# Expert weights through a ring of tiles: a matrix in one 2 MB transfer, where two of 1 MB brought its halves

## The chip, the cores and the metric

The kernel runs on 1 core of a Trainium2 chip (trn2). The metric is the device time of one execution in microseconds; lower is better. One profiled execution supplies the page and the trace from which everything below is read.

## What is computed

The reference is one inference step of a hybrid backbone with four layers. Each layer has a token mixer (pooling in layers 0 and 3, attention in layer 1, Fourier mixing in layer 2) and then a mixture of 16 experts in 4 groups of 4. 128 context tokens and 128 latent tokens of width 1024 go through it, in float32. What the change touches is the experts:

```
def moe(h, router_w, router_b, w_gate, w_up, w_down):
    ...
    g = jnp.einsum('bnd,edf->bnef', h, w_gate)
    u = jnp.einsum('bnd,edf->bnef', h, w_up)
    a = jax.nn.silu(g) * u * gates[..., None].astype(h.dtype)
    return jnp.einsum('bnef,efd->bnd', a, w_down)
```

Every expert has three matrices: gate and up (1024 x 512 each) and down (512 x 1024). Each is 2 MB in float32, so a layer's experts are 48 matrices, 96 MB, and the four layers read 384 MB of them.

## The kernel before

**The ring.** All large weights come through one ring of 12 slots in SBUF (`ring`, line 177). A slot is 128 partitions x 2048 floats, 8 KB a partition, 1 MB in all; what fills a slot is called a unit. SyncE (SP) issues every load of the ring, in one fixed order (`before_experts` and `group`, lines 398 to 422). Unit `u` goes to slot `u % 12`. Before it issues unit `u`, SP waits until unit `u - 12` has been used up (`used`, line 159; the semaphore `s_used` counts units in order). TensorE (PE) in its turn waits for a slot's own semaphore before the first matmul that reads it (`unit`, line 1152), and adds to `s_used` at the last matmul that reads it.

**The order of units.** The table `GROUP_UNITS` (line 68) holds the 24 units of a group of four experts. The blocks come in the order gate and up of expert 0, gate and up of 1, down of 0, gate and up of 2, down of 1, gate and up of 3, down of 2, down of 3. A gate-and-up block is four units: first half of gate, first half of up, second half of gate, second half of up. A down block is two. Ahead of each layer's experts come the units of its mixer and of the conditioning (`BEFORE_EXPERTS`, line 59); the pooling weights are one unit, in packets of 256 floats.

**What PE does in a group** (lines 1596 to 1623): it gathers the tokens of the four experts (`gather`, four pieces), and then per expert multiplies by gate and up together, into two halves of one bank (`gate_up(e, 0)` reads the first halves of both matrices, `gate_up(e, 1)` the second), transposes the result (`turn`), multiplies by down (`down(e)`) and adds into the sums (`combine`). The calls of neighbouring experts are interleaved, so that ScalarE and VectorE have time for what lies between them:

```
                    gate_up(2, 1)
                    down(1)
                    gate_up(3, 0)
                    turn(2)
                    gate_up(3, 1)
                    down(2)
                    turn(3)
                    combine(1, it8)
                    down(3)
```

The mixers and the router of the next layer need the sums of all groups, so that the end of a layer's last group starts the next layer. `s_used` rises by one for each of gate and up at the end of `gate_up(e, 0)`, and again at the end of `gate_up(e, 1)` (lines 1535 and 1536), and by one at each half of `down` (line 1583). ScalarE and VectorE wait on `s_used` too, for the end of the second half (lines 689 and 1098).

Of the kernel before, what the change touches and what calls it, by code (L numbers as in the profile page):

```python
# [14 lines left out]
P = 128  # L15
# [26 lines left out]
RING = 12  # L42
# [7 lines left out]
def ada_units(t):  # L50
    return [("ada", t, b) for b in range(ADA_UNITS)]


def matrix_units(name, c):
# [5 lines left out]
    ada_units(0) + [("pool", 0, 0)] + ada_units(1) + ada_units(2) + ada_units(3),  # L60
# [4 lines left out]
    [("pool", 1, 0)] + ada_units(11),  # L65
# [5 lines left out]
    for kind, h in ([("gate", 0), ("up", 0), ("gate", 1), ("up", 1)] if block == "gu" else [("dn", 0), ("dn", 1)])  # L71
# [7 lines left out]
for _l in range(DEPTH):  # L79
    FIRST_OF_LAYER.append(_n)  # L80
    for _u in BEFORE_EXPERTS[_l]:
        UNIT_AT[_u] = _n
        _n += 1
    EXPERTS_AT.append(_n)
    _n += LAYER_UNITS

# [67 lines left out]
def landed(u, l, base):  # L154

    return base * 32 + (16 * (u // RING + 1) - 128 * l)


def used(u, l, base):

    return base * NU + (u + 1 - LAYER_UNITS * l)


def build(nc, x_prompt, x_sample, cache_k, cache_v, c, c_ctx, ada_w, ada_b, norm1_g, norm2_g, pool_w,
# [4 lines left out]
    with ctx:  # L169
# [221 lines left out]
        def _(sp):  # L391
# [6 lines left out]
            def before_experts(l, base):  # L398
                for n, (kind, a, b) in enumerate(BEFORE_EXPERTS[l]):
                    u = FIRST_OF_LAYER[l] + n  # L400
                    if u >= RING:
                        sp.wait_ge(s_used, used(u - RING, l, base))
                    if kind == "ada":
                        t = a % THIRDS
                        load(u, ada_w[a // THIRDS, b * P:(b + 1) * P, t * UNIT:(t + 1) * UNIT])
                    elif kind == "pool":
                        sp.dma_start(ring[:, u % RING, :].rearrange("p (g b d) -> p g b d", g=4, b=2),
                                     pool_w[a].rearrange("g (b p) d -> p g b d", p=P)).then_inc(s_slot[u % RING], 16)
                    else:
                        w = {"qkv": attn_wqkv, "wo": attn_wo, "four": fourier_w}[kind][0]  # L410
                        load_wide(u, w.rearrange("(b p) n -> p b n", p=P)[:, 4 * b:4 * b + 4, a * 512:(a + 1) * 512])

            def group(l, base, k):
                it = sp.snap(base + k)
                e0 = sp.snap((k & (NG - 1)) * GROUP)
                for v, (kind, e, h) in enumerate(GROUP_UNITS):
                    u = EXPERTS_AT[l] + v
                    sp.wait_ge(s_used, used(u - RING, l, it))
                    sp.sem_inc(s_issue, 1)
                    w = {"gate": moe_w_gate, "up": moe_w_up, "dn": moe_w_down}[kind]  # L420
                    flat = w[l, e0 + e, :, :].rearrange("(p b) n -> p (b n)", p=P)
                    load(u, flat[:, h * UNIT:(h + 1) * UNIT])
# [332 lines left out]
        def _(v):  # L755
# [94 lines left out]
            def mixer_pool(l):  # L850
# [3 lines left out]
                v.wait_ge(s_used, used(UNIT_AT[("pool", j, 0)], l, bases[l]))  # L854
# [296 lines left out]
        def _(pe):  # L1151
            def unit(u, l, base):
                pe.wait_ge(s_slot[u % RING], landed(u, l, base))
                return ring[:, u % RING, :]
# [56 lines left out]
            def mixer_pool(l, base):  # L1211
# [3 lines left out]
                w = unit(UNIT_AT[("pool", j, 0)], l, base).rearrange("p (g b d) -> p g b d", g=4, b=2)  # L1215
                for g in range(4):
                    for s in range(NSEQ):
                        for b in range(2):
                            mm = pe.matmul(ps[:, B_ACC + g, s * 256:(s + 1) * 256], hT[:, 2 * g + b, s * SEQ:(s + 1) * SEQ],  # L1219
                                           w[:, g, b, :], start=(b == 0), stop=(b == 1))  # L1220
                    mm.then_inc(s_used if g == 3 else s_z, 1)
# [246 lines left out]
            for l in range(DEPTH):  # L1468
# [33 lines left out]
                def group(it, g, first):  # L1502
# [18 lines left out]
                    def gate_up(e, h):  # L1521
# [13 lines left out]
                        mg.then_inc(s_used, 1)  # L1535
                        mu.then_inc(s_used, 1)
# [124 lines left out]
```

## Time and profile before

| | |
|---|---|
| median of 3 runs | 1437.86 us (1434.03 to 1440.68) |
| the profiled execution's own time | 1434.42 us |
| its span, first to last instruction | 1432.6 us |
| PE busy | 1312.0 us, 92% of the span |
| DMA | 535.19 MB, 374 GB/s over the span |
| DMA packets | 87257, of them 25760 under 8 KB |
| granted TensorE clock, mean | 0.963 of full speed |

An engine's busy time is the time in which it had an instruction under way. DMA shares are means over the core's 16 DMA engines. The experts of the four layers lie at about 107 to 344, 588 to 816, 916 to 1145 and 1195 to 1424 us of the span.

### The profile page before, as it was taken

What the parts mean: (1) busy time and instruction counts of PE and PEld (TensorE: products, weight loads), DVE (VectorE), ACT (ScalarE), POOL (GpSimd) and SP (SyncE); (2) the same over time, 40 slices, a digit from 0 to 9 for tenths busy, and PEclk for the clock granted to TensorE, in tenths of its full rate; (3) what the DMA queues carried; (4) which work ended last, traced back from release to release, by engine and by line L of the source; (5) the groups of instructions that cost most, each with busy time, mean ns of one, the idle gap of its engine ahead of it and who ended that gap; (6) DMA issues with size and microseconds to landing.
All of it is one profiled execution on the core that took longest, in us unless ns stands there. A gap on an engine that the chain in (4) does not pass through costs nothing.

```text
span 1432.6 us, 18807 instructions
## 1 busy us (share of the span) xinstructions
PE 1312.0 (92%) x6833; PEld 619.3 (43%) x6833; DVE 389.1 (27%) x827; ACT 333.0 (23%) x678; POOL 38.9 (3%) x76
## 2 busy tenths in 40 slices
PE   3889999997999778999999899999999889999996
PEld 1444434334774343534434335534434345444342
DVE  1341222223011442331222311422222343312224
ACT  2222212123010221322212321312212243212122
POOL 3010000000000000000000000000000000000000
PEclk8879999998999889899999999999999989999998
DMA  9999999999968793499999993799999988999995
GB/s 375 420 418 420 421 421 422 422 422 407 333 249 349 305 400 129 168 414 420 422 422 422 421 397 145 294 398 420 421 422 422 416 358 312 412 422 422 422 422 236
DMA packets 87257, 535.19 MB, mean 374 GB/s; under 512 B 11192, under 2 KB 13336, under 8 KB 25760
## 3 DMA queue, kind: packets, MB, share of 16 engines
q1 hardware_dynamic: 82336, 527.47, 90.4%
q0 software_dynamic: 3120, 5.23, 1.1%
q10 hardware_dynamic: 1744, 1.73, 0.4%
q8 instruction: 36, 0.59, 0.2%
q14 instruction: 21, 0.17, 0.0%
HBM read 532.26 MB, written 2.12 MB: 373 GB/s over the span
## 4 chain that ended last, share of the span: by engine, by line
PE 79%; DMA 10%; DVE 6%; ACT 2%; issue 2%; SPq 0%; DVEq 0%; ACTq 0%
PE ps L1531 27%; PE ps L1580 13%; DMA ring<-in_moe_w_up_dram 9%; PE ps L1163 6%; PE ps L1516 5%; PE ps L1269 4%; PE ps L1243 4%; PE ps L1592 3%; PE ps L1282 2%; PE ps L1554 2%; DMA ring<-in_ada_w_dram 2%; PE ps L1565 1%; PE ps L1182 1%; PE ps L1219 1%; PE ps L1547 1%
## 5 line engine op out<-in xcount | busy, mean ns | idle before, releaser
L1531 PE MATMUL ps<-ring,xg 128*64 128x512 f32 x1024 | 466.9, 599 | 9.1 <-DMA ring<-in_moe_w_up_dram 8.9
L1533 PE MATMUL ps<-ring,xg 128*64 128x512 f32 x1024 | 467.1, 599 | 0.0
L1531 PEld LDWEIGHTS ps<-ring,xg 128*64 128x64 f32 x1024 | 132.3, 137 | 266.3 <-issue 258.3
L1580 PE MATMUL ps<-ring,act 128*64 128x512 f32 x1024 | 231.5, 593 | 6.2 <-DVE act L1092 6.1
L1101 DVE SCALAR_TENSOR_TENSOR gb<-ps,gslot,g2x 128x512 f32<-128x512 f32 x128 | 90.2, 746 | 356.5 <-PE ps L1580 356.5
L1580 PEld LDWEIGHTS ps<-ring,act 128*64 128x64 f32 x1024 | 76.0, 137 | 146.3 <-issue 131.3
L1533 PEld LDWEIGHTS ps<-ring,xg 128*64 128x64 f32 x1024 | 132.2, 137 | 0.0
L703 ACT ACTIVATE y_hi<-gb 128x512 fp32r<-128x512 f32 x128 | 77.2, 627 | 196.2 <-DVE gb L1101 117.9
L1163 PE MATMUL ps<-ring,cact 128*32 128x512 f32 x768 | 96.6, 643 | 18.1 <-ACT cact L526 5.6
L690 ACT ACTIVATE gu<-ps 128x512 f32<-128x512 f32 x64 | 38.2, 597 | 225.5 <-PE ps L1533 225.5
L1110 DVE TENSOR_TENSOR y_lo<-gb,y_hi 128x512 fp32r<-128x512 f32 x128 | 84.6, 691 | 17.5 <-ACT y_hi L703 16.4
L695 ACT ACTIVATE sg<-ps 128x256 f32<-128x256 f32 x64 | 24.6, 384 | 205.0 <-PE ps L1565 205.0
L686 ACT ACTIVATE xg<-ps 128x512 f32<-128x512 f32 x64 | 38.2, 597 | 118.7 <-PE ps L1516 118.6
L1592 PE MATMUL ps<-y_hi,onehotT 64*128 64x512 f32 x256 | 57.5, 446 | 6.1 <-DVE y_lo L1110 6.1
L1113 DVE COPY gslot<-ps 128x4 f32<-128x4 f32 x16 | 2.6, 162 | 207.6 <-PE ps L1554 207.6
L1163 PEld LDWEIGHTS ps<-ring,cact 128*32 128x32 f32 x768 | 23.2, 117 | 80.6 <-issue 59.3
L1269 PE MATMUL ps<-hT,ring 128*128 128x256 f32 x256 | 56.2, 380 | 1.8 <-DVE hT L810 1.8
L1516 PE MATMUL ps<-onehot,h_hi 128*128 128x256 f32 x256 | 55.0, 296 | 0.5 <-DVE amul L842 0.5
L1092 DVE TENSOR_TENSOR act<-sg,ps 128x256 f32<-128x256 f32 x64 | 26.8, 419 | 104.9 <-ACT sg L695 104.9
L1269 PEld LDWEIGHTS ps<-hT,ring 128*128 128x128 f32 x256 | 48.3, 190 | 10.2 <-issue 3.8
L1516 PE MATMUL ps<-onehot,h_lo 128*128 128x256 f32 x256 | 51.4, 282 | 0.0
L1592 PE MATMUL ps<-y_lo,onehotT 64*128 64x512 f32 x256 | 50.6, 392 | 0.0
(195 smaller groups left out, 1151.4 us busy)
## 6 DMA issues: line engine op xcount, KB each, us to landing
ring<-in_moe_w_gate_dram SPq DMA_DIRECT2D x128, 1024.0 KB, 16.9
ring<-in_moe_w_up_dram SPq DMA_DIRECT2D x128, 1024.0 KB, 18.4
ring<-in_moe_w_down_dram SPq DMA_DIRECT2D x128, 1024.0 KB, 18.4
ring<-in_ada_w_dram SPq DMA_DIRECT2D x96, 1024.0 KB, 16.8
ring<-in_attn_wqkv_dram SPq DMA_DIRECT2D x12, 1024.0 KB, 14.4
ring<-in_attn_wo_dram SPq DMA_DIRECT2D x4, 1024.0 KB, 11.3
ring<-in_fourier_w_dram SPq DMA_DIRECT2D x4, 1024.0 KB, 19.8
ring<-in_pool_w_dram SPq DMA_DIRECT2D x2, 1024.0 KB, 25.0
```

The lines of the kernel that those rows point to most:

```text
L686: nc.scalar.activation(xg[:, 2 * j:2 * j + 2, :, :].rearrange("p b e s -> p (b e s)"), ps[:, (B_G, B_T)[j % 2], :], ACT.Copy).then_inc(s_x ...
L703: nc.scalar.activation(y_hi[:, s, :], y[:, s, :], ACT.Copy).then_inc(s_yh, 1)
L1101: v.scalar_tensor_tensor(y[:, s, :], ps[:, B_Y, :], gslot[:, e:e + 1], g2x[:, s, :], ALU.mult, ALU.mult).then_inc(s_yf, 1)
L1110: v.tensor_tensor(y_lo[:, s, :], y[:, s, :], y_hi[:, s, :].bitcast(F32), ALU.subtract).then_inc(s_y, 1)
L1163: mm = pe.matmul(ps[32 * j:32 * (j + 1), B_ADA, :], cact[:, i, :], w[:, j * 512:(j + 1) * 512], start=(i == 0), stop=(i == ADA_UNITS - 1))
L1243: mm = pe.matmul(ps[:, banks[2 * cc + s], :], src[:, 4 * h + b, s * SEQ:(s + 1) * SEQ], w[:, b * 512:(b + 1) * 512], start=(h == 0 and b = ...
L1269: mm = pe.matmul(ps[:, job_bank(i + n), d * T:(d + 1) * T], w[b // 4][:, at:at + P], hT[:, b, :], start=(b == 0), stop=(b == DB - 1))
L1516: mm = pe.matmul(ps[:, (B_G, B_T)[j % 2], d * 256:(d + 1) * 256], h[:, s, b * P:(b + 1) * P], onehot[:, s, :, 0:SLOTS], start=(n2 == 0), s ...
L1531: mg = pe.matmul(ps[0:SLOTS, B_GU, :], xg[:, b, e, :], wg[:, i * F:(i + 1) * F], start=(b == 0), stop=(b == DB - 1))
L1533: mu = pe.matmul(ps[SLOTS:P, B_GU, :], xg[:, b, e, :], wu[:, i * F:(i + 1) * F], start=(b == 0), stop=(b == DB - 1))
L1580: mm = pe.matmul(ps[r * SLOTS:(r + 1) * SLOTS, B_Y, :], act[:, j, :], w[:, i * D + r * HALF:i * D + (r + 1) * HALF], start=(j == 0), stop= ...
L1592: mm = pe.matmul(ps[:, B_ACC + 2 * s + r, :], onehotT[part, e, s * SEQ:(s + 1) * SEQ], of[part, s, :], start=False, stop=False, skip_group ...
```

## The change

A matrix of an expert now comes in one transfer of 2 MB, 16 KB a partition, into two slots side by side. The table lists a block as both halves of gate and then both halves of up. SP walks it in steps of two, waits until both slots are free (`used(u + 1 - RING, ...)`) and counts the landing on the even slot's semaphore alone. PE waits for that semaphore of the whole matrix (`told`) before either half. `gate_up` releases nothing after the first half and all four slots after the second; `down` releases slot by slot as before. So that the experts start on an even slot, the pooling weights are split into two units that fill half a slot each. Loads ahead of the experts are otherwise the same; `ODD_LANDED` gives the count that an odd slot's semaphore has when such a load has landed.

```diff
 GROUP_UNITS = [
     (kind, e, h)
     for block, e in (("gu", 0), ("gu", 1), ("dn", 0), ("gu", 2), ("dn", 1), ("gu", 3), ("dn", 2), ("dn", 3))
-    for kind, h in ([("gate", 0), ("up", 0), ("gate", 1), ("up", 1)] if block == "gu" else [("dn", 0), ("dn", 1)])
+    for kind, h in ([("gate", 0), ("gate", 1), ("up", 0), ("up", 1)] if block == "gu" else [("dn", 0), ("dn", 1)])
 ]
...
+ODD_LANDED = {u: 16 * sum(1 for o in UNIT_AT.values() if o % RING == u % RING and o <= u) for u in UNIT_AT.values() if u % 2}
+
+
+def of_experts(u):
+    return any(at <= u < at + LAYER_UNITS for at in EXPERTS_AT)
...
 def landed(u, l, base):
 
+    if u in ODD_LANDED:
+        return ODD_LANDED[u]
     return base * 32 + (16 * (u // RING + 1) - 128 * l)
...
             def group(l, base, k):
                 it = sp.snap(base + k)
                 e0 = sp.snap((k & (NG - 1)) * GROUP)
-                for v, (kind, e, h) in enumerate(GROUP_UNITS):
+                for v in range(0, NU, 2):
+                    kind, e, _ = GROUP_UNITS[v]
                     u = EXPERTS_AT[l] + v
-                    sp.wait_ge(s_used, used(u - RING, l, it))
+                    at = u % RING
+                    sp.wait_ge(s_used, used(u + 1 - RING, l, it))
                     sp.sem_inc(s_issue, 1)
                     w = {"gate": moe_w_gate, "up": moe_w_up, "dn": moe_w_down}[kind]
-                    flat = w[l, e0 + e, :, :].rearrange("(p b) n -> p (b n)", p=P)
-                    load(u, flat[:, h * UNIT:(h + 1) * UNIT])
+                    sp.dma_start(ring[:, at:at + 2, :].rearrange("p a n -> p (a n)"),
+                                 w[l, e0 + e, :, :].rearrange("(p b) n -> p (b n)", p=P)).then_inc(s_slot[at], 16)
...
             def unit(u, l, base):
-                pe.wait_ge(s_slot[u % RING], landed(u, l, base))
+                told = u - u % 2 if of_experts(u) else u
+                pe.wait_ge(s_slot[told % RING], landed(told, l, base))
                 return ring[:, u % RING, :]
...
-                        mg.then_inc(s_used, 1)
-                        mu.then_inc(s_used, 1)
+                        if h == 1:
+                            mg.then_inc(s_used, 2)
+                            mu.then_inc(s_used, 2)
```

The rest of the diff is the pooling weights: two entries in `BEFORE_EXPERTS`, a transfer of two channel groups each, two waits in `mixer_pool` on PE, and `s_used` raised by two at its end.

SP's order, in the group loop of layer 0, from the gate and up of expert 1 on (`REGISTER_ALU` and `ISA` are the loop's address and semaphore arithmetic). Before:

```order
L393 DMA ring<-in_moe_w_gate_dram 128x2048
L418 REGISTER_ALU
L393 DMA ring<-in_moe_w_up_dram 128x2048 [waits s_used]
L418 REGISTER_ALU
L393 ISA [waits s_used]
L393 DMA ring<-in_moe_w_gate_dram 128x2048
L418 REGISTER_ALU
L393 DMA ring<-in_moe_w_up_dram 128x2048 [waits s_used]
L418 REGISTER_ALU
L393 DMA ring<-in_moe_w_down_dram 128x2048 [waits s_used]
L418 REGISTER_ALU
L393 DMA ring<-in_moe_w_down_dram 128x2048 [waits s_used]
```

Now:

```order
L433 ISA [waits s_used]
L433 DMA ring<-in_moe_w_gate_dram 128x4096
L430 REGISTER_ALU
L433 DMA ring<-in_moe_w_up_dram 128x4096 [waits s_used]
L430 REGISTER_ALU
L433 DMA ring<-in_moe_w_down_dram 128x4096 [waits s_used]
```

Six loads with a wait for a slot each have become three with a wait for two slots each. The order of the matrices is the same.

PE's order around the two halves of expert 3's gate and up (`s_slotN` are the slots' landings, `s_guc` and `s_prod` work of ScalarE and VectorE; the many matmuls of a half differ in nothing but their operands and are left out after the second). Before:

```order
L1531 MATMUL ps<-ring,xg 64x512 [waits s_slot2,s_slot1,s_guc]
L1533 MATMUL ps<-ring,xg 64x512
L1565 MATMUL ps<-const,gu 128x128 [waits s_prod,s_guc]
L1565 MATMUL ps<-const,gu 128x128 x3
L1531 MATMUL ps<-ring,xg 64x512 [waits s_slot4,s_slot3]
L1533 MATMUL ps<-ring,xg 64x512
```

Now:

```order
L1548 MATMUL ps<-ring,xg 64x512 [waits s_slot4,s_slot2,s_guc]
L1550 MATMUL ps<-ring,xg 64x512
L1583 MATMUL ps<-const,gu 128x128 [waits s_prod,s_guc]
L1583 MATMUL ps<-const,gu 128x128 x3
L1548 MATMUL ps<-ring,xg 64x512 [waits s_slot4,s_slot2]
L1550 MATMUL ps<-ring,xg 64x512
```

The first half now waits for the landing of both whole matrices (slots 2 and 4 stand for the pairs 2, 3 and 4, 5); the second half's wait names the same two and is met by then. Nothing else on PE has another place.

## Rows read from the trace of the kernel before

**Rows 1.** the page: 40 slices of the span (tenths busy of the DMA engines, GB/s).

```profile
DMA  9999999999968793499999993799999988999995
GB/s 375 420 418 420 421 421 422 422 422 407 333 249 349 305 400 129 168 414 420 422 422 422 421 397 145 294 398 420 421 422 422 416 358 312 412 422 422 422 422 236
```

**Rows 2.** the page: the chain that ended last, by engine.

```profile
PE 79%; DMA 10%; DVE 6%; ACT 2%; issue 2%; SPq 0%; DVEq 0%; ACTq 0%
```

**Rows 3.** the page: costliest groups of instructions (busy, mean ns, idle before them).

```profile
L1531 PE MATMUL ps<-ring,xg 128*64 128x512 f32 x1024 | 466.9, 599 | 9.1 <-DMA ring<-in_moe_w_up_dram 8.9
```

**Rows 4.** the page: SP's queue (packets, MB, share); an issue (KB, median us to landing).

```profile
q1 hardware_dynamic: 82336, 527.47, 90.4%
...
ring<-in_moe_w_gate_dram SPq DMA_DIRECT2D x128, 1024.0 KB, 16.9
```

**Rows 5.** timeline of PE (start us, us), layer 1: expert 3 of two groups.

```profile
625.36 0.59 PE L1531 MATMUL ps<-ring,xg 128*64 128x512 f32 x1
...
629.48 0.64 PE L1531 MATMUL ps<-ring,xg 128*64 128x512 f32 x1
...
638.68 3.65 PE L1580 MATMUL ps<-ring,act 128*64 128x512 f32 x16 [0.41 <-DVE act L1092]
...
695.18 3.66 PE L1580 MATMUL ps<-ring,act 128*64 128x512 f32 x16 [0.41 <-DVE act L1092]
```

**Rows 6.** timeline of PE, layer 0, expert 3: waits for the up matrix's halves.

```profile
207.43 0.61 PE L1531 MATMUL ps<-ring,xg 128*64 128x512 f32 x1 [0.72 <-DMA ring<-in_moe_w_up_dram]
...
262.10 0.61 PE L1531 MATMUL ps<-ring,xg 128*64 128x512 f32 x1 [2.13 <-DMA ring<-in_moe_w_up_dram]
...
267.08 0.61 PE L1531 MATMUL ps<-ring,xg 128*64 128x512 f32 x1 [0.74 <-DMA ring<-in_moe_w_up_dram]
```

**Rows 7.** timeline of PE, layer 0, last group, expert 3.

```profile
321.75 0.82 PE L1531 MATMUL ps<-ring,xg 128*64 128x512 f32 x1 [2.14 <-DMA ring<-in_moe_w_up_dram]
...
322.36 1.06 PE L1531 MATMUL ps<-ring,xg 128*64 128x512 f32 x1
...
327.62 0.64 PE L1531 MATMUL ps<-ring,xg 128*64 128x512 f32 x1
```

**Rows 8.** timeline of PE, last waits of layers 1, 2 and 3.

```profile
799.63 0.64 PE L1531 MATMUL ps<-ring,xg 128*64 128x512 f32 x1 [0.58 <-DMA ring<-in_moe_w_up_dram]
...
1128.04 0.61 PE L1531 MATMUL ps<-ring,xg 128*64 128x512 f32 x1 [0.72 <-DMA ring<-in_moe_w_up_dram]
...
1406.98 0.61 PE L1531 MATMUL ps<-ring,xg 128*64 128x512 f32 x1 [0.73 <-DMA ring<-in_moe_w_up_dram]
```

**Rows 9.** timeline of PE, layer 1, first group: ends of gate_up's halves.

```profile
593.71 0.51 PE L1516 MATMUL ps<-onehot,h_hi 128*128 128x256 f32 x2
...
599.40 1.09 PE L1547 MATMUL ps<-const,onehot 128*128 128x128 f32 x8
...
609.76 3.60 PE L1580 MATMUL ps<-ring,act 128*64 128x512 f32 x16
```

**Rows 10.** timeline of SP's DMA issues, layer 1: qkv weights, and the experts' restart.

```profile
368.28 4.01 SPq L396 DMA_DIRECT2D ring<-in_attn_wqkv_dram  x4
...
594.01 0.33 SPq L393 DMA_DIRECT2D ring<-in_moe_w_gate_dram  x1
```

**Rows 11.** windows: busy us (x) of PE, PEld, DVE, ACT, POOL; clock, DMA share, GB/s.

```profile
374.00:382.00 8.00, 8.00 (x39) 7.03 (x38) 0.00 (x0) 0.60 (x1) 0.00 (x0) 1.00 1.04 386
1000.00:1100.00 100.00, 99.19 (x534) 44.32 (x532) 24.49 (x41) 22.14 (x41) 0.00 (x0) 1.00 1.01 422
594.00:600.00 6.00, 6.00 (x37) 3.34 (x37) 0.00 (x0) 1.65 (x3) 0.00 (x0) 1.00 0.84 309
600.00:606.00 6.00, 6.00 (x40) 3.46 (x39) 1.49 (x3) 1.18 (x3) 0.00 (x0) 1.00 1.00 378
606.00:612.00 6.00, 6.00 (x32) 2.12 (x31) 0.42 (x1) 0.98 (x2) 0.00 (x0) 1.00 0.85 313
612.00:618.00 6.00, 6.00 (x34) 2.36 (x32) 2.92 (x5) 1.65 (x3) 0.00 (x0) 1.00 0.98 367
```

More of the change, by code:

```diff
@@ L59 @@
 BEFORE_EXPERTS = [
-    ada_units(0) + [("pool", 0, 0)] + ada_units(1) + ada_units(2) + ada_units(3),
+    ada_units(0) + matrix_units("pool", 0) + ada_units(1) + ada_units(2) + ada_units(3),
     matrix_units("qkv", 0) + ada_units(4)[:4] + matrix_units("qkv", 1) + ada_units(4)[4:] + matrix_units("qkv", 2)
@@ L64 @@
     ada_units(9) + matrix_units("four", 0) + ada_units(10)[:4] + matrix_units("four", 1) + ada_units(10)[4:],
-    [("pool", 1, 0)] + ada_units(11),
+    matrix_units("pool", 1) + ada_units(11),
 ]
@@ L406, in before_experts @@
                     elif kind == "pool":
-                        sp.dma_start(ring[:, u % RING, :].rearrange("p (g b d) -> p g b d", g=4, b=2),
-                                     pool_w[a].rearrange("g (b p) d -> p g b d", p=P)).then_inc(s_slot[u % RING], 16)
+                        sp.dma_start(ring[:, u % RING, 0:UNIT // 2].rearrange("p (g b d) -> p g b d", g=2, b=2),
+                                     pool_w[a, 2 * b:2 * b + 2].rearrange("g (b p) d -> p g b d", p=P)).then_inc(s_slot[u % RING], 16)
                     else:
@@ L853, in mixer_pool @@
                 v.tensor_copy(ztok[:, 1, :, :].rearrange("p s n -> p (s n)"), ps[:, B_ACC + 1, :]).then_inc(s_zd, 1)
-                v.wait_ge(s_used, used(UNIT_AT[("pool", j, 0)], l, bases[l]))
+                v.wait_ge(s_used, used(UNIT_AT[("pool", j, 1)], l, bases[l]))
                 v.tensor_copy(ztok[:, 3, :, :].rearrange("p s n -> p (s n)"), ps[:, B_ACC + 3, :]).then_inc(s_zd, 1)
@@ L1214, in mixer_pool @@
                 sums_out(l)
-                w = unit(UNIT_AT[("pool", j, 0)], l, base).rearrange("p (g b d) -> p g b d", g=4, b=2)
                 for g in range(4):
+                    if g % 2 == 0:
+                        w = unit(UNIT_AT[("pool", j, g // 2)], l, base)[:, 0:UNIT // 2].rearrange("p (g b d) -> p g b d", g=2, b=2)
                     for s in range(NSEQ):
@@ L1219, in mixer_pool @@
                             mm = pe.matmul(ps[:, B_ACC + g, s * 256:(s + 1) * 256], hT[:, 2 * g + b, s * SEQ:(s + 1) * SEQ],
-                                           w[:, g, b, :], start=(b == 0), stop=(b == 1))
-                    mm.then_inc(s_used if g == 3 else s_z, 1)
+                                           w[:, g % 2, b, :], start=(b == 0), stop=(b == 1))
+                    if g < 3:
+                        mm.then_inc(s_z, 1)
+                    else:
+                        mm.then_inc(s_used, 2)
             def pool_tokens(l):
```

## The prediction

> **What bounds the kernel now.** I read the slices of the page first. DMA moves 420 to 422 GB/s in slice after slice and falls off only where mixers run [rows 1]; that is its ceiling here (422 over 100 us of experts) [rows 11]. The chain of waits names PE for 79% and DMA for 10% [rows 2]. Both are right: in layer 1, `down(3)` of two groups starts 56.50 us apart with no wait for a transfer [rows 5], which is PE's pace, while the same landing in two groups of layer 0 lies 267.08 - 207.43 = 59.65 us apart [rows 6], which is DMA's pace. A group is 24 units of 1 MB, so a unit takes 59.65 / 24 = **2.485 us** in the queue and PE could use one every 2.354 us.
>
> DMA therefore falls 3.15 us behind in each group, and the ring's 12 units, full when a layer's experts begin, just cover that: in layers 1, 2 and 3 PE first waits in the last group, at `gate_up(3, 1)`, for 0.58, 0.72 and 0.73 us [rows 8]. Layer 0 never has a full ring and waits for DMA in three groups [rows 6, 7]. All of PE's waiting for up matrices is 8.9 us [rows 3]. So the end of every layer's experts hangs on one event, the landing of expert 3's up matrix in the last group, and on what PE still has to do behind it.
>
> **The change, part by part**, against the profiled execution's own time, 1434.42 us. The median of the three runs is 3.4 us above that; the last step adds it.
>
> *1. PE needs the whole matrix.* Before, `gate_up(3, 0)` ran while the second halves were still on their way, and only `gate_up(3, 1)` waited for the landing. Now both halves wait for it. The first half and the transposes between take 629.48 - 625.36 = **4.12 us** [rows 5], and they move behind the landing, in each of four layers. Down of expert 3 lands 4 units later, 9.9 us, and `down(3)` starts 13.3 us after `gate_up(3, 0)` [rows 5], so it doesn't become the later one.
>
> *2. The ring is refilled later.* In layers 1 to 3 DMA stands still when the experts begin, with 12 units landed. Before, the first two slots came free at 593.71 us [rows 9], and SP issued 0.3 us later [rows 10]. Now the first four come free at the end of `gate_up(0, 1)`, 599.40 [rows 9]. That isn't 5.7 us lost, since DMA ran with pauses before: the four windows from 594 to 618 us carried (309 + 378 + 313 + 367) GB/s x 6 us = 8.20 MB [rows 11], which at 422 GB/s is 19.4 us, as if it had run without a pause from 598.6 on. A restart costs about 6 - 309 x 6 / 422 = 1.6 us (first window). With the change: 599.4 + 0.3 + 1.6 = 601.3; the four units then last until 611.1, the next four slots come free at 609.76 [rows 9] and their data would start at 611.7, a second pause of 0.6. So it is as if from 601.9, **3.3 us later**. In layer 0 nothing restarts: transfers wait in the queue there (the median landing is 16.9 us after the issue [rows 4], while the transfer itself takes 2.5), so 5.7 us less lead leaves the engines supplied. Nor do they run dry later: while PE holds the four slots of a gate and up (twice 4.1 us at most), eight others, 20 us of transfers, are landed or queued.
>
> *3. Each byte may come faster.* No row shows packets of 16 KB, so the price is bounded by two others. Four qkv loads, 2 KB a packet, issued at 368.28 [rows 10], ran at 386 GB/s; the experts, 8 KB a packet, run at 422 [rows 11]. Per unit that is 2.717 against 2.485 us, 0.232 us for 24 more packets on each of 16 engines, 9.65 ns a packet. A unit has 8 packets on each engine now and the equivalent of 4 after: 0.039 us less, **2.446 us** (429 GB/s), if a row of 16 KB travels as one packet. The other end is nothing, if it is cut at 8 KB. Longer packets were not slower in either pair of rows, so a loss is left out. I take the first end, since rows of 8 KB are not cut now: 480 transfers of 128 rows, 20 of 512, 2 of 1024, 4 of 128 and 16 closing packets for each of the 506 make 82336, which is what SP's queue counted [rows 4]. Up to the deciding landing 92 units come in this way in layer 0 (3.6 us earlier) and 80 after the restart in each other layer (3.1 us). The per-transfer cost, if the 0.08 us above 435 GB/s is one, would halve too and give the same.
> The Trainium skill's "DMA: Bandwidth & Descriptors", section "Where 436 GB/s comes from", puts the fabric's ceiling at 435 GB/s; no run here shows it, the 422 lies below it. By it a unit could at best take 2.41 us, and the sum below would come to about +4 us in place of +16.
>
> *4. TensorE's clock.* After a wait of 2.14 us the last group of layer 0 ran its first half at 1.06 us a matmul for 0.59, the lower of the two clock levels, and the second half began 5.87 us after the first in place of 4.12, 1.75 more [rows 7]; after 2.13 us in the group before nothing fell [rows 6]. PE will now meet waits of about this length once a group. Those inside a layer are swallowed by the next wait; the last of a layer is not. I take half, 0.9 us a layer (ends: 0 and 1.75).
>
> *Edits at nothing:* 192 fewer issues on SP, which waits for slots most of the time; were it late, each would cost 0.33 us [rows 10]. The two half-filled pooling units take one slot more ahead of layer 0's experts, behind the same queue, and were long landed in layer 3. The waits of ScalarE and VectorE on `s_used` fall at the same matmul as before.
>
> **Sum.** Layer 0: the deciding landing would have been at 267.08 + 59.65 = 326.7; minus 3.6, plus 4.12, plus 0.9 is 328.1 for the second half, which began at 327.62 [rows 7]: +0.5. Layers 1 to 3: +3.3 - 3.1 + 4.1 + 0.9 = +5.2 each. Together **+16.1 us, 1450.5** in the profiled execution's terms, **1454** for the median. Late next is still expert 3's up matrix, as before.
>
> **The rivals.**
> *A, no faster bytes:* the row is cut again, or 422 is a limit that packets have no part in, so that the change's one gain isn't there. Then layer 0 gives +4.1 and the others +8.3: +29.0, a median of 1467 (1463 to 1470 with no clock falls or all). For it: the plateau is flat and the 2 KB rows are also farther apart in HBM, which may be what slows them.
> *B, just enough:* bytes come at about 435 GB/s: near +4, a median of 1441.
> *C, faster than before:* PE never waits. All terms scale with what a unit saves, s: 29.0 - 332 s is zero at s = 0.087 us, **2.398 us a unit, 437 GB/s**. Beyond that the change gains. At 2.354 us the waits of layer 0 (three groups, 3 x 3.15) and of the others (2.0) go: about -11, a median of 1426. Against it: no stretch of the experts is above 422. The Trainium skill's "DMA: Bandwidth & Descriptors", section "Measured", shows 16 MB moving at 425 GB/s and 1 MB at 341, and its fit charges a transfer 2.0 us besides its bytes; if that were paid in the queue, half as many transfers would save 1 us a unit and bring C about. The trace speaks against: a queued 1 MB takes 2.485 us in all.
>
> **How the numbers follow.** The forecast gets 0.55, A 0.25, B 0.12, C 0.08. About 0.5%, 7.2 us, is what a measurement here can tell from no change. Faster is C, 0.08. Same is B and a little of the forecast, 0.16. The rest, 0.76, is slower. The forecast's own range is 1448 to 1465: the clock to both ends (3.5 us either way) and the restart between 2.6 us, without the second pause, and 5.7, without credit for the old pauses. The whole range, 1441 to 1469, takes in B's time and nearly all of A.
>
> **What would show it.** Right: windows of the experts at about 429 GB/s; in layers 1 to 3 the first issue about 5.5 us later, measured from the layer's first gather; PE's waits for DMA at `gate_up(3, 0)`, some 2 us once a group from the second or third on, none at `gate_up(3, 1)`; 82336 packets of SP's queue become some 54700 (384 x 128 rows halved, 16 closing packets fewer for 190 transfers). Wrong: 422 GB/s still (A); no PE wait in layers 1 to 3 (C); DMA pauses inside a layer after its second group, which no step here has; waits at `down`.

## The result, and the profile after

| | before | the change |
|---|---|---|
| median | 1436.01 us (4 runs) | 1455.64 us (4 runs, 1451.42 to 1458.69) |
| ratio | | 1.013, interval 1.0089 to 1.017 |
| profiled execution, span | 1434.42, 1432.6 us | 1453.43, 1451.7 us |

The change is slower, by 1.3%. The page after it: slices of the span (tenths busy of the DMA engines, GB/s), SP's queue, the chain that ended last, and the group of gate matmuls (busy, mean ns, idle before them).

```profile
DMA  9999999999967893499999974699999966999994
GB/s 376 420 422 426 428 427 428 429 428 372 346 219 319 338 359 134 171 429 428 427 429 429 415 280 192 267 417 427 429 428 428 416 273 265 425 429 428 427 430 186
...
q1 hardware_dynamic: 54720, 527.45, 87.8%
...
PE 73%; DMA 16%; DVE 6%; issue 2%; ACT 2%; SPq 1%; DVEq 0%; ACTq 0%
...
L1548 PE MATMUL ps<-ring,xg 128*64 128x512 f32 x1024 | 472.4, 605 | 19.4 <-DMA ring<-in_moe_w_up_dram 19.3
```

The bytes did come faster: the plateau of 420 to 422 GB/s [rows 1] is now one of 427 to 429, with a third of the packets gone. And yet more of the chain is DMA, 16% where it was 10% [rows 2]. The last row is where the time went. TensorE waits 19.3 us for up matrices in place of 8.9 [rows 3], 10.4 more, and its gate matmuls, which read the same data, take 472.4 us in place of 466.9, 5.5 more: the clock fell behind four of the waits (after 263.49, 741.81, 1134.06 and 1363.10 us), where before it fell behind one, and a fall costs 1.75 us [rows 7]. That is 15.9 us of the 19.1 by which the span grew.

The timeline of TensorE after (start us, us; in brackets the wait and what ended it): all waits of layers 0 and 1, and the last ones of layers 2 and 3.

```profile
146.02 0.61 PE L1548 MATMUL ps<-ring,xg 128*64 128x512 f32 x1 [2.30 <-DMA ring<-in_moe_w_up_dram]
204.74 0.61 PE L1548 MATMUL ps<-ring,xg 128*64 128x512 f32 x1 [2.27 <-DMA ring<-in_moe_w_up_dram]
263.49 0.61 PE L1548 MATMUL ps<-ring,xg 128*64 128x512 f32 x1 [2.04 <-DMA ring<-in_moe_w_up_dram]
322.26 0.61 PE L1548 MATMUL ps<-ring,xg 128*64 128x512 f32 x1 [0.35 <-DMA ring<-in_moe_w_up_dram]
...
683.06 0.64 PE L1548 MATMUL ps<-ring,xg 128*64 128x512 f32 x1 [0.67 <-DMA ring<-in_moe_w_up_dram]
741.81 0.74 PE L1548 MATMUL ps<-ring,xg 128*64 128x512 f32 x1 [2.04 <-DMA ring<-in_moe_w_up_dram]
800.55 0.64 PE L1548 MATMUL ps<-ring,xg 128*64 128x512 f32 x1 [0.32 <-DMA ring<-in_moe_w_up_dram]
...
1134.06 0.61 PE L1548 MATMUL ps<-ring,xg 128*64 128x512 f32 x1 [2.08 <-DMA ring<-in_moe_w_up_dram]
...
1421.83 0.61 PE L1548 MATMUL ps<-ring,xg 128*64 128x512 f32 x1 [0.29 <-DMA ring<-in_moe_w_up_dram]
```

Every wait now stands once a group at `gate_up(3, 0)`; in layer 1 waits began only in the last group [rows 8] and now begin in the second. The waits lie 58.72 to 58.77 us apart, which is a group of 24 units in the queue: 58.75 / 24 = 2.448 us a unit, where it was 2.485 [rows 6]. Where a wait is only 0.3 us, the clock had fallen a group earlier, so that TensorE came later to the same landing.

The restart of the transfers in layer 1, SP's issues and the windows after them (as in rows 10 and 11):

```profile
599.98 0.33 SPq L433 DMA_DIRECT2D ring<-in_moe_w_up_dram  x1
...
610.55 0.33 SPq L433 DMA_DIRECT2D ring<-in_moe_w_gate_dram  x1
```

```profile
600.00:606.00 6.00, 6.00 (x40) 3.51 (x38) 1.49 (x3) 1.54 (x3) 0.00 (x0) 1.00 0.86 319
606.00:612.00 6.00, 6.00 (x32) 2.34 (x32) 0.42 (x1) 0.98 (x2) 0.00 (x0) 1.00 1.00 404
612.00:618.00 6.00, 6.00 (x32) 2.15 (x28) 2.76 (x4) 1.48 (x3) 0.00 (x0) 1.00 0.93 380
1000.00:1100.00 100.00, 96.13 (x500) 40.09 (x496) 26.18 (x42) 20.94 (x38) 0.00 (x0) 1.00 1.01 428
```

The first transfer starts at 599.98, where it was 594.01 [rows 10]; the layer itself began 0.37 us later (588.31 for 587.94), so 5.6 of these 6 us are the change's.

For the experiments I use one more measure, read from each kernel's timeline: from a layer's first gather to the start of its last `down(3)`. In us, by layer:

| kernel | 0 | 1 | 2 | 3 |
|---|---|---|---|---|
| before | 229.3 | 220.9 | 221.2 | 221.4 |
| the change | 229.7 | 225.6 | 227.7 | 226.75 |
| whole wait alone | 235.1 | 225.55 | 225.5 | 225.2 |
| late release alone | 229.6 | 224.0 | 225.5 | 224.7 |
| both, 1 MB transfers | 235.7 | 230.1 | 231.4 | 230.2 |

The change adds 0.4, 4.7, 6.5 and 5.35 us here, 16.9 in all. The other 2.2 of the span's 19.1 lie in the mixers between, whose length differs from run to run (layer 1's was 250.8 to 256.1 us over the kernels of this study, nothing in its code having been changed but the ring's loads).

### The profile page after: what moved, and what is told of

It is laid out like the page before. It is cut to its first block, busy times and chain, and to the rows that moved or that the text cites. A ratio compares the mean times of both kernels' runs of the same rounds, so it can differ in the third digit from the quotient of the medians.

```text
span 1451.7 us, 17979 instructions
## 1 busy us (share of the span) xinstructions
PE 1321.7 (91%) x6833; PEld 619.4 (43%) x6833; DVE 389.0 (27%) x827; ACT 332.8 (23%) x678; POOL 38.8 (3%) x76
## 3 DMA queue, kind: packets, MB, share of 16 engines
q1 hardware_dynamic: 54720, 527.45, 87.8%
## 4 chain that ended last, share of the span: by engine, by line
PE 73%; DMA 16%; DVE 6%; issue 2%; ACT 2%; SPq 1%; DVEq 0%; ACTq 0%
PE ps L1548 25%; DMA ring<-in_moe_w_up_dram 14%; PE ps L1598 9%; PE ps L1176 6%; PE ps L1533 5%; PE ps L1286 4%; PE ps L1260 4%; PE ps L1610 3%; PE ps L1299 2%; PE ps L1572 2%; DMA ring<-in_ada_w_dram 2%; PE ps L1583 1%; PE ps L1233 1%; PE ps L1195 1%; PE ps L1404 1%
## 5 line engine op out<-in xcount | busy, mean ns | idle before, releaser
L1548 PE MATMUL ps<-ring,xg 128*64 128x512 f32 x1024 | 472.4, 605 | 19.4 <-DMA ring<-in_moe_w_up_dram 19.3
L1550 PE MATMUL ps<-ring,xg 128*64 128x512 f32 x1024 | 472.7, 605 | 0.0
L1598 PE MATMUL ps<-ring,act 128*64 128x512 f32 x1024 | 231.4, 593 | 6.1 <-DVE act L1104 6.0
## 6 DMA issues: line engine op xcount, KB each, us to landing
ring<-in_ada_w_dram SPq DMA_DIRECT2D x96, 1024.0 KB, 14.7
ring<-in_fourier_w_dram SPq DMA_DIRECT2D x4, 1024.0 KB, 14.7
```

Of the source, the lines that this page charges most:

```text
L1548: mg = pe.matmul(ps[0:SLOTS, B_GU, :], xg[:, b, e, :], wg[:, i * F:(i + 1) * F], start=(b == 0), stop=(b == DB - 1))
L1550: mu = pe.matmul(ps[SLOTS:P, B_GU, :], xg[:, b, e, :], wu[:, i * F:(i + 1) * F], start=(b == 0), stop=(b == DB - 1))
L1598: mm = pe.matmul(ps[r * SLOTS:(r + 1) * SLOTS, B_Y, :], act[:, j, :], w[:, i * D + r * HALF:i * D + (r + 1) * HALF], start=(j == 0), stop= ...
```

## The experiments

Ratios are to the kernel before on the same chip in the same series of runs. Its median was 1439.24 us beside experiments 1 to 3 and the adjacent partitions of 4, 1435.51 beside the two rows of 8 KB of 4 and experiments 5 and 6, 1437.01 beside the alternate partitions of 4 and experiment 7, and 1437.89 beside experiment 8.

**1. The whole wait alone** (into the kernel before: 1 MB transfers and releases by halves stay, TensorE waits for both halves of a matrix first).

```diff
-                        wg, wu = unit(ug, l, it), unit(uu, l, it)
+                        for hh in range(h, 2):
+                            wg, wu = unit(at + AT_IN_GROUP[("gate", e, hh)], l, it), unit(at + AT_IN_GROUP[("up", e, hh)], l, it)
+                        wg, wu = ring[:, ug % RING, :], ring[:, uu % RING, :]
...
-                            w = unit(at + AT_IN_GROUP[("dn", e, h)], l, it)
+                            for hh in range(h, 2):
+                                unit(at + AT_IN_GROUP[("dn", e, hh)], l, it)
+                            w = ring[:, (at + AT_IN_GROUP[("dn", e, h)]) % RING, :]
```

> The kernel before, with one edit: PE waits for both halves of gate and of up before the first half of gate_up, and for both halves of down before its first; transfers stay at 1 MB, slots are released half by half. Theory (the end of a layer's experts hangs on the landing of the last up matrix, and 4.1 us of work move behind it): +4.1 us in each of four layers, with the clock's 0 to 1.75 us on top, in all +16 to +20 us, 1451 to 1456; the landings themselves (GB/s, first issue) as before. Rival (the ring's lead hides which half is waited for): no change, within 5 us of before.

1458.98 us, ratio 1.0136 (1.0099 to 1.0174). Layers 1 to 3 grew by 4.6, 4.3 and 3.8 us, on average 4.2 against the 4.12 that was worked out; layer 0 grew by 5.8, and behind its last wait the clock fell. Its last waits in layers 0 and 1:

```profile
325.65 0.61 PE L1533 MATMUL ps<-ring,xg 128*64 128x512 f32 x1 [2.53 <-DMA ring<-in_moe_w_up_dram]
...
808.98 0.64 PE L1533 MATMUL ps<-ring,xg 128*64 128x512 f32 x1 [2.42 <-DMA ring<-in_moe_w_up_dram]
```

Nothing else was changed, so the wait for whole matrices alone costs as much as the whole change.

**2. The late release alone** (into the kernel before).

```diff
-                        mg.then_inc(s_used, 1)
-                        mu.then_inc(s_used, 1)
+                        if h == 1:
+                            mg.then_inc(s_used, 2)
+                            mu.then_inc(s_used, 2)
```

> The kernel before, with one edit: gate_up gives its four slots back together after the second half; transfers stay at 1 MB and PE waits half by half. Theory (the refill of the ring starts 3.3 us later in layers 1 to 3, and DMA never catches up): +10 us, about 1445, PE's last wait in layers 1 to 3 about 4 us where it was 0.6 to 0.7, layer 0 unchanged. Rival (5.7 us of lead lost at the first release count in full): +17 us. Rival (DMA's pauses before hid it): no change.

1448.69 us, ratio 1.0071 (1.0043 to 1.0099). Layer 0 is unmoved, layers 1 to 3 grew by 3.1, 4.3 and 3.3 us, on average 3.6. In layer 1 the last group waits at both halves now, where it waited for 0.58 us at the second alone [rows 8]:

```profile
795.64 0.61 PE L1531 MATMUL ps<-ring,xg 128*64 128x512 f32 x1 [2.20 <-DMA ring<-in_moe_w_up_dram]
800.55 0.64 PE L1531 MATMUL ps<-ring,xg 128*64 128x512 f32 x1 [0.67 <-DMA ring<-in_moe_w_up_dram]
```

**3. Both costs without the gain** (the change, with a matrix in two transfers of 1 MB and 8 KB rows).

```diff
-                    sp.dma_start(ring[:, at:at + 2, :].rearrange("p a n -> p (a n)"),
-                                 w[l, e0 + e, :, :].rearrange("(p b) n -> p (b n)", p=P)).then_inc(s_slot[at], 16)
+                    flat = w[l, e0 + e, :, :].rearrange("(p b) n -> p (b n)", p=P)
+                    for h in range(2):
+                        load(u + h, flat[:, h * UNIT:(h + 1) * UNIT])
...
```

The rest makes TensorE wait for both transfers of a matrix.

> The changed kernel with its transfers cut in two again: the same order, waits and releases as the change, but 1 MB a transfer in rows of 8 KB. Theory (longer packets are the one gain of the change): the experts at 422 GB/s as before, about +27 to +29 us against before, 1461 to 1465, so 9 to 11 us slower than the change. Rival (the size of transfers had no part): as the change, +19 us.

1464.36 us, ratio 1.0184 (1.0147 to 1.022). The plateau is back, and the deciding landing of layer 0 is later than the change's 322.26:

```profile
325.96 0.74 PE L1550 MATMUL ps<-ring,xg 128*64 128x512 f32 x1 [2.53 <-DMA ring<-in_moe_w_up_dram]
```

```profile
1000.00:1100.00 100.00, 94.68 (x484) 38.81 (x485) 25.05 (x42) 19.13 (x35) 0.00 (x0) 1.00 1.01 421
```

325.96 - 322.26 = 3.7 us is what the faster bytes are worth in layer 0. This is Rival A's kernel: 25.1 us above before, where A gave 29, and 5.5 above the change, where 9 to 11 were expected. The four stretches are 17.6 us longer than the change's. The clock fell behind the last wait in all four layers here and in one of the change's, three falls of 1.75 us; without them 12.4 us are left for the faster bytes, where the prediction had 3.6 + 3 x 3.1 = 12.9. Less the same three falls the stretches are 29.3 us above before, which is about the 18.5 of experiment 1 and the 11.0 of experiment 2 together.

**4. Is it the packet or the transfer?** Three kernels were meant to tell whether a row of 16 KB or a transfer of 2 MB saves the time. The first names the destination and the source as two rows of 8 KB a partition, in one transfer.

```diff
-                    sp.dma_start(ring[:, at:at + 2, :].rearrange("p a n -> p (a n)"),
-                                 w[l, e0 + e, :, :].rearrange("(p b) n -> p (b n)", p=P)).then_inc(s_slot[at], 16)
+                    sp.dma_start(ring[:, at:at + 2, :],
+                                 w[l, e0 + e, :, :].rearrange("(p b) n -> p (b n)", p=P).rearrange("p (a n) -> p a n", a=2)).then_inc(s_slot[at], 16)
```

> The changed kernel with the 16 KB of a partition written as two rows of 8 KB in one transfer of 2 MB. If that gives packets of 8 KB (some 79300 on SP's queue for 54720), theory (the cost lies on a packet): 422 to 423 GB/s in the experts and the time of the cut transfers, +25 to +28 us against before. Rival (the cost lies on a transfer): 428 GB/s and the time of the change, +17 to +20 us. If the packets stay at 16 KB it is the change again, and tells nothing apart.

SP's queue has 54720 packets, as with the change: rows that touch on both sides travelled as one packet. So it was the change once more, 1452.05 us, ratio 1.0111 (1.0071 to 1.015), and told nothing apart.

The other two keep rows of 16 KB and halve the transfer, by partitions. In the first, each of a matrix's two transfers fills 64 adjacent partitions; in the second, every other partition. TensorE waits for both transfers.

```diff
...
+                    flat = w[l, e0 + e, :, :].rearrange("(p b) n -> p (b n)", p=P)
+                    for h in range(2):
+                        part = slice(h * 64, (h + 1) * 64)
+                        sp.dma_start(ring[part, at:at + 2, :].rearrange("p a n -> p (a n)"), flat[part, :]).then_inc(s_slot[at + h], 16)
...
```

```diff
-                        part = slice(h * 64, (h + 1) * 64)
+                        part = slice(h, P, 2)
```

> The changed kernel with each matrix in two transfers of 64 partitions x 16 KB: as many transfers as before, but rows of 16 KB. Theory (the cost lies on a packet, 9.65 ns): 428 GB/s and 54720 + 192 x 16 = 57800 packets, the time of the change, +17 to +21 us against before. Rival (the cost lies on a transfer): 422 GB/s and +27 to +29 us.

> The run of 64 partitions a transfer again, but each of the two transfers of a matrix takes every second partition (0, 2, 4, ... and 1, 3, 5, ...) in place of the lower and the upper 64: 16 KB rows, 1 MB transfers, 57,700 packets or so. Theory A (the half rate of 217 GB/s came from the 64 partitions lying side by side, and the cost that the change saves lies on the packet): 426 to 429 GB/s in the window from 1000 to 1100 us, and the time of the change, 15 to 20 us above the kernel before. Theory B (side by side, but the saved cost lies on the transfer): 421 to 423 GB/s and 25 to 29 us above, as the change with 1 MB transfers of 8 KB rows. Theory C (64 rows in one transfer halve the rate wherever they lie): 217 GB/s and some 2240 us.

SP's queue and the window of the kernel with adjacent partitions:

```profile
q1 hardware_dynamic: 57792, 527.47, 95.2%
```

```profile
1000.00:1100.00 100.00, 56.48 (x256) 23.71 (x252) 13.65 (x22) 11.13 (x20) 0.00 (x0) 0.79 1.01 217
```

and of the one with alternate partitions:

```profile
q1 hardware_dynamic: 57792, 527.47, 88.2%
```

```profile
1000.00:1100.00 100.00, 95.89 (x500) 40.50 (x498) 26.15 (x42) 20.97 (x38) 0.00 (x0) 1.00 1.01 428
```

The first was a miss of both theories: 2248.32 us, ratio 1.5626 (1.5565 to 1.5688), at 217 GB/s, half the rate with the same packets and the engines as busy (share 1.01). The second answers the question: 1452.97 us, ratio 1.0126 (1.0083 to 1.0169), 428 GB/s. Transfers of 1 MB with rows of 16 KB are as fast as transfers of 2 MB, those of 1 MB with rows of 8 KB are not. The time is saved by the row of 16 KB, which travels as one packet; that the number of transfers has a part in it doesn't show. Whether what counts is a cost of each packet or the longer piece that is read from HBM at once, no run here tells: in all of them the two go together.

The Trainium skill's "SBUF — State Buffer", section "Door 1: The DMA port swizzle (why `[64,N]` ≈ `[32,N]`)", says that partitions 0 to 63 reach 8 of the 16 ports through which DMA writes, and puts their asymptote at 218 GB/s; the trace agrees with 217. By its table every other partition reaches all 16, and 428 agrees with that too. Its section "Can I just issue two DMAs to hit both halves?" says that only a transfer spanning all 128 partitions does; 428 GB/s with 64 of them speaks against it.

**5. Halves where it decides** (the change, with gate and up of expert 3 in halves again, in the old order and released by halves; then of experts 0 and 3).

```diff
+SPLIT = (3,)
...
+                    if kind != "dn" and e in SPLIT:
+                        for i in (v, v + 1):
+                            name, _, h = GROUP_UNITS[i]
+                            sp.wait_ge(s_used, used(EXPERTS_AT[l] + i - RING, l, it))
...
+                            sp.dma_start(ring[:, (EXPERTS_AT[l] + i) % RING, :], flat[:, h * UNIT:(h + 1) * UNIT]).then_inc(done, 16)
...
-                        if h == 1:
+                        if e in SPLIT:
+                            mg.then_inc(s_used, 1)
+                            mu.then_inc(s_used, 1)
+                        elif h == 1:
```

> The changed kernel, but gate and up of each group's expert 3 (4 of 24 units) come in halves of 1 MB again, are waited for half by half and released half by half. Theory: the 4.1 us behind the deciding landing go in all four layers, five sixths of the faster bytes stay: layer 0 about -3 us against before, layers 1 to 3 +0.7 each from the later refill, in all within 4 us of before and 16 to 20 us below the change; waits only at the second half of expert 3. Rival (the refill, or the later release, is what costs): 10 us or more above before.

> As the run with halves for expert 3, and gate and up of expert 0 in halves too, so that the first slots of a layer come free where they did before. Theory: the refill starts as before, two thirds of the faster bytes stay (0.026 us a unit): layer 0 about -2.4 us, layers 1 to 3 lose their last waits of 0.6 to 0.7, in all -3 to -6 us, 1430 to 1434 where before is 1436. Rival (mixed sizes cost at each step between them): not below before.

Expert 3 alone: 1442.27 us, ratio 1.0041 (1.0022 to 1.0061). Most of the loss is gone, less than expected, and the last wait of each layer has moved to `gate_up(2, 0)`; in layers 0 and 1:

```profile
308.02 0.61 PE L1565 MATMUL ps<-ring,xg 128*64 128x512 f32 x1 [1.24 <-DMA ring<-in_moe_w_up_dram]
...
782.37 0.61 PE L1565 MATMUL ps<-ring,xg 128*64 128x512 f32 x1 [1.15 <-DMA ring<-in_moe_w_up_dram]
```

I had overlooked that expert 2's whole up is nearly as late: it lands 6 units before expert 3's, 14.7 us, and TensorE needs it 12.2 us before (613.19 and 625.36 in the trace of before). So only some 2.5 of the 4.1 us come back before the next wait binds; the four stretches together came out 9.2 us shorter than the change's, 2.3 a layer. TensorE also waits at `gate_up(0, 0)` of later groups, for 0.7 to 1.1 us.

Experts 0 and 3: 1448.28 us, ratio 1.0078 (1.0047 to 1.0108), a plain miss. The refill, which it was to mend, began earlier but brought no more. SP's first three issues in layer 1, whose first gather starts at 587.46, and a window between the last two:

```profile
593.48 0.33 SPq L446 DMA_DIRECT2D ring<-in_moe_w_up_dram  x1
599.17 0.33 SPq L446 DMA_DIRECT2D ring<-in_moe_w_down_dram  x1
609.69 0.33 SPq L441 DMA_DIRECT2D ring<-in_moe_w_gate_dram  x1
```

```profile
606.00:612.00 6.00, 6.00 (x30) 2.01 (x28) 0.42 (x1) 0.88 (x2) 0.00 (x0) 1.00 0.26 52
```

The first issue stands 6.0 us behind the first gather, where it stood 6.1 before, but the third, expert 3's gate, 22.2 us behind, as with the change (610.55 - 588.31) and with expert 3 alone. It goes to a slot of expert 1, and those are still released four at once; meanwhile the engines run dry, at 52 GB/s. In the kernel of experiment 6, which has expert 1 in halves too, it stands 18.1 us behind (607.01 - 588.95). In the 100 us from 5 us behind the first gather on, this kernel moved 387 GB/s, the one with expert 3 alone 388 and the change 389, where before moved 398 and the kernel of experiment 6 moves 401. So halves for expert 0 without expert 1 gain nothing at the refill. Of the 7.1 us by which its span exceeds that of expert 3 alone, 1.8 lie in the four stretches; the rest lies outside the experts, and its cause stays open.

**6. Only the downs whole** (gate and up all in halves: `SPLIT = (0, 1, 2, 3)`).

> The changed kernel with all gate and up matrices in halves of 1 MB as before; only the down matrices, whose landing nothing hangs on, come whole. Theory: one third of the faster bytes (0.013 us a unit), no later refill, nothing behind the deciding landing: layer 0 -1.2 us, the others up to -0.7 each, in all -1 to -4 us. Rival (down waits whole and becomes the later landing): +3.6 us a layer, +14.

1439.82 us, ratio 1.0025 (1.0006 to 1.0044). The forecast of a gain was wrong; `down(2)` waits for its whole matrix in every group of layer 0 and in the last of each other layer:

```profile
330.35 3.65 PE L1618 MATMUL ps<-ring,act 128*64 128x512 f32 x16 [1.24 <-DMA ring<-in_moe_w_down_dram]
...
804.84 3.65 PE L1618 MATMUL ps<-ring,act 128*64 128x512 f32 x16 [1.22 <-DMA ring<-in_moe_w_down_dram]
```

**7. Whole only where there is room** (gate and up of experts 2 and 3 and down of 2 and 3 in halves everywhere, gate and up of 0 and 1 in halves in a layer's first group; then with down of 0 and 1 the only whole ones).

```diff
+HALVES = {True: ("gu0", "gu1", "gu2", "gu3", "dn2", "dn3"), False: ("gu2", "gu3", "dn2", "dn3")}
...
-HALVES = {True: ("gu0", "gu1", "gu2", "gu3", "dn2", "dn3"), False: ("gu2", "gu3", "dn2", "dn3")}
+HALVES = {True: ("gu0", "gu1", "gu2", "gu3", "dn2", "dn3"), False: ("gu0", "gu1", "gu2", "gu3", "dn2", "dn3")}
```

> Whole matrices only where the first use of a matrix comes late enough by the rows of the kernel before (down of experts 0 and 1 always, gate and up of experts 0 and 1 in the second to fourth group of a layer); halves for gate and up of experts 2 and 3, down of 2 and 3, and everything in a layer's first group but down 0 and 1, so that the refill is the kernel before's. Theory (the wait that decides is set by halves of expert 3's up, and nothing whole binds): bytes move at 424 to 427 GB/s in the steady stretches, 1.5 us less in layer 0 and 0.6 in each of the others, 3.5 us below the kernel before (0 to 5 below); waits of TensorE once a group at the third expert's second half, none over 0.3 us at a whole matrix. Rival (every rate gained is given back at some whole matrix or at the release of two slots at once): 0 to 4 us above, with waits at gate_up(0,0), gate_up(1,0) or the first half of a down.

> Only down of experts 0 and 1 whole, all else in halves as before (a quarter of an eighth of the units fewer: 8 of 32 halves in a group's pairs). Theory: 423 to 424 GB/s, no wait at a whole matrix, 0 to 2 us below the kernel before. Rival (the release of both slots of a down together delays what is issued behind it): 0 to 3 us above, and a later landing of expert 3's halves.

1434.70 us, ratio 0.9986 (0.9966 to 1.0005), and 1433.47, ratio 0.9985 (0.9967 to 1.0004): by the medians 2.3 and 3.5 us below before (0 to 5 and 0 to 2 were forecast), by the ratios 2.0 and 2.2, and neither can be told from no change. They moved 426 and 423 GB/s in the window from 1000 to 1100. No loss is left that can be measured; little is there to gain, since layers 1 to 3 waited 0.6 to 0.7 us each [rows 8]. The signs were not those of the theory, which had no wait of weight at a whole matrix: in the first kernel TensorE waited at `gate_up(0, 0)` of later groups, as the rival had it, for up to 2.76 us, in the second at `down(1)` in layer 0, for up to 0.59:

```profile
167.31 1.11 PE L1583 MATMUL ps<-ring,xg 128*64 128x512 f32 x1 [2.76 <-DMA ring<-in_moe_w_up_dram]
```

```profile
196.84 3.65 PE L1636 MATMUL ps<-ring,act 128*64 128x512 f32 x16 [0.59 <-DMA ring<-in_moe_w_down_dram]
```

They cost nothing that shows at the end of the layer: layer 0's last `down(3)` starts at 335.95 and 335.07 us, no later than the 336.87 of before.

**8. Whole transfers, another order of work.** If both halves are needed at once only because TensorE multiplies gate and up side by side, then multiplying the whole gate first and the whole up after it should make 2 MB transfers harmless. A matrix is split by columns over both halves of the array, in matmuls of 256 columns, for experts 1 to 3; ScalarE's copies and the reads of `act` follow the new layout.

```diff
...
+                        for b in range(DB):
+                            w = ws[b // 4][:, (b % 4) * F:(b % 4 + 1) * F].rearrange("p (m j) -> p m j", j=FB)
+                            for c in range(2):
+                                mm = pe.matmul(ps[c * SLOTS:(c + 1) * SLOTS, B_GU, t * 256:(t + 1) * 256].rearrange("p (m j) -> p m j", j=2),
+                                               xg[:, b, e, :], w[:, :, 2 * c:2 * c + 2], start=(b == 0), stop=(b == DB - 1))
+                        mm.then_inc(s_used, 2)
...
```

> 2 MB transfers for gate and up of experts 1 to 3 everywhere, for down of 0 and 1, and for gate and up of expert 0 in the second to fourth group of a layer; halves for the rest. TensorE multiplies experts 1 to 3 matrix by matrix: gate_up(e, 0) is the whole gate, split by columns over both halves of the array, gate_up(e, 1) the whole up, and each releases its two slots at its end. So the wait for the last landing again has only half of the block behind it, with rows of 16 KB. Theory (the change loses by PE's need of both halves at once and by the late release, not by the 2 MB): 425 to 428 GB/s, waits of TensorE at gate_up(3, 1) and none at gate_up(3, 0), the refill as in the kernel before; layer 0 gets 2.9 us shorter, the others 0.6 each, 5 us below the kernel before (0 to 5 below) and 18 to 20 below the change. Rival (matmuls of 256 columns with a weight load each run slower than 512): a matrix takes more than the 3.4 us of a half before; at 0.25 us a pair in place of 0.213 it is 4 us in every group, some 35 us above the kernel before, without waits for transfers in layers 1 to 3.

1447.76 us, ratio 1.0079 (1.0055 to 1.0102): the rival was right, and the theory in part. The groups of matmuls (experts 1 to 3, then expert 0) and the timeline of layer 1:

```profile
L1588 PE MATMUL ps<-ring,xg 128*64 128x256 f32 x3072 | 367.8, 390 | 0.0
...
L1604 PE MATMUL ps<-ring,xg 128*64 128x512 f32 x256 | 116.7, 598 | 2.6 <-DMA ring<-in_moe_w_up_dram 2.6
```

```profile
625.07 3.80 PE L1588 MATMUL ps<-ring,xg 128*64 128x256 f32 x32
628.79 0.66 PE L1642 MATMUL ps<-const,gu 128*128 128x128 f32 x4
```

Experts 1 to 3 no longer wait for any transfer, with whole matrices and 427 GB/s in the window from 1000 to 1100; layer 0's last `down(3)` starts at 333.91 us where it was 336.87, 3.0 earlier (2.9 were expected), though 1.75 of that can be the clock, which had fallen there before [rows 7]. But a matrix takes 628.79 - 625.07 = 3.72 us where a half of both took 3.53 (625.36 to 628.89 before). Six such parts a group, 12 groups and 0.19 us make 13.7 us in layers 1 to 3, less the 2.0 of their waits [rows 8]: 11.7, where those layers grew by 12.0 together. TensorE had become the bound. So the theory isn't shown by itself: six times 0.19 us make a group 1.1 us longer and put TensorE some 4 us later by the end of a layer, and all waits of layer 1 were 3.0 us in the change (0.67 + 2.04 + 0.32), so that its slower matmuls alone could have hidden them. Whether the 0.19 us come from the doubled weight loads or from reading every other pair of columns wasn't tried.

## Why the prediction was right

Forecast were 1454 us, slower; measured were 1455.64. In the profiled execution's terms the sum was +16.1; the four layers grew by 16.9 and the mixers, in which it had no term, by 2.2. By the medians the growth was 19.6. That the forecast lies only 1.6 us from the measured time is partly luck: it added 3.4 us for the median of three runs of before (1437.86), and with the fourth run that median is 1436.01.

*Step 1, the whole matrix,* 4.12 us a layer: 4.2 where it stands alone (experiment 1). Right in place too: in the change every wait is at `gate_up(3, 0)`, none at `down`.

*Step 2, the refill,* 3.3 us in layers 1 to 3: 3.6 alone (experiment 2). With the change, the three windows from 600 to 618 carried (319 + 404 + 380) GB/s x 6 us = 6.62 MB, at its 428 GB/s 15.5 us, so the transfers ran as if without a pause from 602.5, or 602.2 by the layer's own start; 601.9 was worked out. The four windows of before gave 598.6. The restart's lower end in the forecast's range, 2.6 us, is 2.7 by its own figures (601.3 - 598.6).

*Step 3, faster bytes,* 2.446 us a unit: 2.448, 428 GB/s, and 54720 packets of some 54700. 3.6 us in layer 0: 3.7 (experiment 3). Over all layers 12.4 of 12.9 us (experiment 3). The step took its 9.65 ns from packets of 2 and 8 KB, and experiment 4 shows that the row is what counts, not the transfer. The Trainium skill's "DMA: Bandwidth & Descriptors", section "Anatomy of one DMA — SWDGE (gpsimd) path", puts a fixed cost of about 2.0 us on each transfer that GpSimd issues, beside its bytes, the fit that Rival C draws on. For transfers that SP issues and that queue behind each other none shows here, since 1 MB and 2 MB transfers of the same rows both run at 428.

*Step 4, the clock,* half of 1.75 us a layer: it fell behind the last wait in one layer of four, layer 2. Windows of 4 us behind the last waits of layers 1 and 2 (the granted clock is the third number from the end):

```profile
800.60:804.60 4.00, 4.00 (x20) 1.43 (x20) 2.53 (x4) 1.26 (x2) 0.00 (x0) 1.00 1.01 428
1134.10:1138.10 4.00, 4.00 (x12) 1.54 (x14) 0.82 (x2) 0.09 (x1) 0.00 (x0) 0.58 1.00 426
```

Behind the wait of 0.32 us TensorE ran at 2.4 GHz, behind that of 2.08 mostly at 1.2. From the first half to the last `down(3)` layer 2 took 15.1 us, layer 1 13.4. Over five kernels that wait there (the change, 1, 3, and of 4 the two rows of 8 KB and the alternate partitions) it fell in 1, 1, 4, 0 and 0 of four layers, 6 of 20 and 0.5 us a layer on average, after waits of 2.08 to 2.61 us; others as long left it alone (2.53 us in experiment 1, layer 2). So 0.9 was somewhat high for the mean of a term that comes or doesn't, and it can't be read off the wait's length. Inside the layers the change's other three falls were swallowed by the next wait, as forecast: a wait of about 2.0 us shrank to 0.35, 0.32 and 0.29.

*Sum.* Layer 0: +0.5 forecast, +0.4 in its stretch; but its mixer was 1.6 us shorter, so that its last `down(3)` came 1.2 earlier than before, partly because the clock of before had fallen there [rows 7] and now didn't. Layers 1 to 3: +5.2 forecast, 4.7, 6.5 and 5.35 measured. Without the clock that was 4.3 forecast and 4.7, 4.8 and 5.35 measured: the other terms, the refill's among them, came out larger and the clock's smaller, and the two errors offset each other in part. Why layer 3 lost most stays open.

*The rivals.* A needed 422 GB/s; its kernel exists (experiment 3) and lies 25.1 us above before, where the change lies 19.6 above. B and C needed 435 or more; no slice of the page is above 430. And with whole matrices only where there is room for them, the 2 to 4 us that were gained can't be told from no change (experiment 7).

## What to carry to other kernels

A larger transfer is paid for by what its consumer can no longer do before the last byte lands, and by how late its room comes free: price both against the few per cent that the bytes gain, at the one landing that ends the stage. Look for the next landing as well: when the latest is mended, the matrix 6 units before it binds only 2.5 us later. If longer rows are wanted, lengthen only those with room to spare, which broke even here (experiment 7); another order of consuming them cost TensorE more than the rows gave (experiment 8).

## What the runs showed of the hardware

- Two queued transfers that fill 64 adjacent partitions each ran at 217 GB/s, two that fill alternate partitions at 428, with the same 57792 packets and every DMA engine busy.
- One packet carried 16 KB, and two rows of 8 KB that touch on both sides went as one packet too (54720 packets). Per unit of 1 MB, 8 KB packets took 2.485 us and 16 KB packets 2.448.
- 32 matmuls of 256 columns, each with its own weight load, took 3.72 us in pairs where 16 of 512 columns took 3.53.
